# New order tables, banks and first loads in a windowed-attention and convolution encoder layer

## What was changed

The periodic tables of all five engines get another order, and several stages another bank (for instance `ga1`, `ga2` and `k` on bank 6, `q1` on bank 7, `cv2` on 5, `cv3` on 2, `tr2` on 1). `tr3` comes behind `gc1` instead of ahead of it. In the fill, `rb+1` comes behind `gv1`; x unit 0 is loaded by two DMAs and not four; the load of x unit 2 also waits for weight slice w4; GpSimd's four `dg` multiplies wait until the bank of `rb1` is released; and ScalarE executes a small Tanh before its first stage. The drain tables are as they were. A semaphore `s_table` is only counted up.

```diff
--- before.py
+++ after.py
@@ -32,33 +32,33 @@
 
 
 PE_ORDER = """
-    rb@4 cv0@0 sc02@6 cv1@1 sc10@6 cv2@2 sc11@6 sb0@0 sb1 cv3@3 k@4 pv00@5 oa0@2 v@4 ob0 pv01@5
-    gl0@1 oa1@2 tr0@5 gl1@4 ob1 sc12@6 gv0@1 oa2@2 gv1@4 pv10@5 ob2 sc20@6 pv11@5 gl2@1 sc21@6 gv2@4
-    tr1@5 sc22@6 ss0@2 gl3@3 sc30@6 gv3@1 pv20@5 sb2 ss1 ss2 sc31@6 sb3 ga0@4 pv21@5 sc32@6 ss3 q0@3
-    ga1@1 oa3@2 tr2@5 q1@0 ob3 pv30@5 q2@4 lnm@0 lnr@1 ga2@4 q3@2 pv31@5 ga3@3 gc0@2 sc00+1@6 tr3@5
-    gc1@4 gc2@2 gc3@3 sc01+1@6
+    rb@4 cv0@0 sc02@6 cv1@1 sc10@6 cv2@5 sb0@0 sc11@6 sb1 cv3@2 k@6 pv00@5 v@4 oa0@2 pv01@5 ob0
+    gl0@1 oa1@2 sc12@6 ob1 tr0@5 gl1@4 gv0@1 gv1@4 pv10@1 pv11@5 oa2@2 sc20@6 ob2 gl2@1 sc21@6 gv2@4
+    sc22@6 tr1@5 ss0@2 gl3@3 sc30@6 gv3@1 pv20@5 sc31@6 sb2 ss1 ga0@4 pv21@1 ss2 ss3 sb3 sc32@6 q0@3
+    ga1@6 tr2@1 q1@7 oa3@2 ob3 pv30@5 q2@4 lnm@0 lnr@1 ga2@6 q3@2 pv31@5 ga3@3 gc0@2 sc00+1@6 gc1@4
+    tr3@5 sc01+1@6 gc2@2 gc3@3
 """
 ACT_ORDER = """
-    gct3-1 ex01 ya0 ex02 yb0 ya1 ex10 yb1 ya2 ex11 yb2 ya3 yb3 ke ve oq0 gt0 sq0 sq1 mt0 gt1 ex12
-    oq1 ex20 oq2 gt2 ex21 mt1 ex22 sq2 gt3 ex30 sq3 ex31 gat0 ex32 qe0 gat1 mt2 qe1 qe2 oq3 ta0 gat2
-    qe3 ta1 gat3 gct0 mt3 ex00+1 ta2 gct1 gct2 ta3
+    gct3-1 ex01 ya0 ex02 yb0 ya1 ex10 yb1 ex11 ya2 yb2 ya3 ke yb3 ve sq0 gt0 oq0 mt0 ex12 gt1 oq1
+    sq1 ex20 oq2 ex21 ex22 gt2 mt1 sq2 gt3 ex30 ex31 sq3 ex32 gat0 gat1 mt2 qe0 qe1 oq3 qe2 ta0 gat2
+    qe3 ta1 gat3 gct0 ex00+1 ta2 gct1 mt3 ta3 gct2
 """
 DVE_ORDER = """
-    gcd2-1 y3-1 xn0 xn1 gcd3-1 xn2 xn3 mu01 mu02 mu10 mu11 pd00 od0 pd01 of0 od1 mu12 gu0 of1 gu1
-    pd10 od2 pd11 mu20 mu21 gu2 of2 mu22 mu30 gu3 pd20 mu31 pd21 va mu32 vb gad0 vc gad1 vd od3 td0
-    pd30 td1 of3 y0 pd31 y1 gad2 td2 gcd0 gad3 td3 y2 gcd1 mu00+1 xs+1
+    xn0 y3-1 gcd2-1 xn1 xn2 gcd3-1 xn3 mu01 mu02 mu10 pd00 mu11 od0 pd01 of0 mu12 od1 gu0 pd10 of1
+    gu1 pd11 od2 of2 mu20 gu2 mu21 mu22 pd20 gu3 mu30 mu31 pd21 va vb gad0 mu32 vc vd gad1 pd30 od3
+    td0 td1 y0 gad2 pd31 td2 y1 gcd0 gad3 td3 of3 y2 gcd1 mu00+1 xs+1
 """
 POOL_ORDER = """
-    z3-1 yp0 yp1 yp2 yp3 ma00 ma01 op0 op1 ma10 ma11 op2 ma20 ma21 op3 ma30 z0 ma31 z1 z2
+    yp0 z3-1 yp1 ma00 yp2 op0 ma01 op1 ma10 ma11 op2 yp3 ma20 ma21 op3 ma30 z0 ma31 z1 z2
 """
 SP_ORDER = """
-    ldt st0 xl2 st1 xl3 st2 R xl0+1 st3 xl1+1
+    ldt st0 xl2 st1 xl3 st2 xl0+1 R st3 xl1+1
 """
 
 
 PE_FIRST = (
     "ss0@4 ss1 ss2 ss3",
-    "rb@3 ss0@4 ss1 ss2 ss3 k@0 v@1 rb+1@6 gl0@2 gv0@5 gl1@7 gv1@0 gl2@1 gv2@2 gl3@5 gv3@3",
+    "rb@3 ss0@4 ss1 ss2 ss3 k@0 v@1 gl0@2 gv0@5 gl1@7 gv1@0 rb+1@6 gl2@1 gv2@2 gl3@5 gv3@3",
     "k@7 v@0 gl0@1 gv0@2 gl1@5 gv1@3 ss0@4 ss1 gl2@7 gv2@0 ss2 ss3 gl3@1 gv3@2 q0@5 q1@3 q2@6 q3@7 "
     "ga0@0 ga1@1 ga2@2 ga3@5 gc0@0 gc1@1 gc2@2 gc3@3")
 ACT_FIRST = (
@@ -306,9 +306,9 @@
 
 
         s_const = {n: sem("c_" + n) for n in ("ng", "dww", "cvec", "kb", "id", "id32", "sink", "fg")}
-        s_w, s_x0 = [sem("w%d" % i) for i in range(14)], [sem("x0_%d" % i) for i in range(4)]
+        s_w, s_x0 = [sem("w%d" % i) for i in range(14)], [sem("x0_%d" % i) for i in range(2)]
         s_memset, s_iota, s_dg = sem("memset"), sem("iota"), sem("dg")
-        s_identb, s_half, s_df = sem("identb"), sem("half"), sem("df")
+        s_identb, s_half, s_df, s_table = sem("identb"), sem("half"), sem("df"), sem("table")
         s_dabs, s_mask, s_esink = sem("dabs"), sem("mask"), sem("esink")
         s_etmp, s_et, s_et1 = sem("etmp"), sem("et"), sem("et_mid")
 
@@ -370,13 +370,15 @@
                         h.dma_start(out=dst, in_=src).then_inc(s_const[n], 16)
                 elif kind == "ldt":
                     if x == 0:
-                        for p in range(4):
-                            h.dma_start(out=XT[:, 2 * p:2 * p + 2, :].rearrange("p k c -> p (k c)"),
-                                        in_=xT_d[0, :, 1024 * p:1024 * p + 1024]).then_inc(s_x0[p], 16)
+                        for p in range(2):
+                            h.dma_start(out=XT[:, 4 * p:4 * p + 4, :].rearrange("p k c -> p (k c)"),
+                                        in_=xT_d[0, :, 2048 * p:2048 * p + 2048]).then_inc(s_x0[p], 16)
                     else:
                         if x >= 2:
 
                             released(h, ("rb", 0 if x == 2 else x - 1, ()))
+                        if x == 2:
+                            h.wait_ge(s_w[4], 16)
                         h.dma_start(out=x_of(x)[:, :, :].rearrange("p k c -> p (k c)"),
                                     in_=xT_d[x, :, :]).then_inc(s_xr if x == 1 else s_xt, 16)
                 elif kind == "R":
@@ -596,6 +598,8 @@
             for n, dst, src in (("id", identf, ident_d), ("id32", id32, id32_d), ("ng", ng[:], ng_d),
                                 ("dww", dww, dww_d.rearrange("p a b -> p (a b)"))):
                 a.dma_start(out=dst, in_=src).then_inc(s_const[n], 16)
+            a.wait_ge(s_memset, 1)
+            a.activation(out=SS[:, 0:1], in_=nhalf[:], func=AF.Tanh).then_inc(s_table, 1)
             for kind, x, ix, _ in act_walk:
                 stage = (kind, x, ix)
                 if kind == "et":
@@ -619,9 +623,9 @@
                     a.activation(out=esink[:], in_=esink[:], func=AF.Exp).then_inc(s_esink, 1)
                 elif kind == "sq":
                     p = ix[0]
-                    if x == 0:
-                        a.wait_ge(s_x0[p], 16)
-                    elif p == 0:
+                    if x == 0 and p % 2 == 0:
+                        a.wait_ge(s_x0[p // 2], 16)
+                    elif x and p == 0:
                         if x == 1:
                             a.wait_ge(s_xr, 16)
                         else:
@@ -991,6 +995,7 @@
                     if x == 0:
                         g.wait_ge(s_const["id32"], 16)
                         g.wait_ge(s_const["dww"], 16)
+                        released(g, ("rb", 1, ()))
                     g.tensor_tensor(out=DG[:, 4 * x:4 * x + 4, :, :].rearrange("p c m o -> p (c m) o"),
                                     in0=id32.unsqueeze(1).to_broadcast([128, 32, 32]),
                                     in1=dww[:, 32 * x:32 * x + 32].unsqueeze(2).to_broadcast([128, 32, 32]),
```

## The program it belongs to

```python
def hybrid_layer(x, norm_g, w_in, sink, dw_w, dw_b, ln_g, ln_b, w_out):
    h = rms_norm(x, norm_g)
    proj = h @ w_in                                   # 1024 x 2816
    q, k, v, g_attn, u_conv, g_conv = jnp.split(proj, SPLITS, axis=-1)
    attn = windowed_gqa(q, k, v, sink)                # 8 heads, 2 kv heads, |t-s| <= 128, ALiBi, sink
    conv = conformer_conv(u_conv, dw_w, dw_b, ln_g, ln_b)  # GLU, depthwise width 31, LayerNorm, SiLU
    mix = jnp.concatenate([attn * jax.nn.silu(g_attn), conv * jax.nn.silu(g_conv)], axis=-1)
    return x + mix @ w_out
```

## The kernel as it stood

| what | before |
|---|---|
| median of 3 | 1218.67 us (1218.59 to 1219.7) |
| profiled execution | 1218.73 us, span of its slowest core 1217.0 us |
| spans of the eight cores | 1211.0 to 1217.0 us |
| TensorE busy | 1144.4 us (94%), weight loads 553.7 us beside it |
| VectorE, ScalarE, GpSimd busy | 851.1, 699.5, 287.7 us |
| TensorE busy, 0 to 60 us | 30.8 us |
| TensorE busy, 75 to 1100 us | 1008.3 of 1025 us |
| TensorE busy, 376 to 440 us (one period is near 64 us) | 63.25 of 64 us |
| TensorE busy, 1100 us to the end | 90.3 of 117 us |
| DMA share in 15 to 75 us; in 75 to 1100 us | about 1.0; 0.40 |
| chain that ended last | PE 82%, DVE 6%, issue 5%, DMA 3%, POOL 2% |

### Its profile

The page is one execution under the profiler, slowest core; times in us unless marked ns, Lnnn a source line. Parts: engine busy times, 40 slices in busy tenths (PEclk is TensorE's granted clock), DMA queues, the critical chain, the costliest instruction groups (busy, mean ns, idle before and its releaser), DMA issues.

```text
span 1217.0 us, 28721 instructions; the slowest of 8 cores (1211.0 to 1217.0 us)
## 1 busy us (share of the span) xinstructions
PE 1144.4 (94%) x9548; PEld 553.7 (45%) x9548; DVE 851.1 (70%) x1610; ACT 699.5 (57%) x1029; POOL 287.7 (24%) x410
## 2 busy tenths in 40 slices
PE   3799999999999999999999999999999999999875
PEld 1444444444444444454444444444444444444332
DVE  4535767769576776968677695867769586777686
ACT  3436565666556466656556575565656556564662
POOL 4001131312222131222213122221312222131233
PEclk9999999999999999999999999999999999999997
DMA  9981435333453533345353434535343453514404
GB/s 215 201 148 71 109 105 143 106 121 93 139 143 102 147 105 115 98 140 143 105 143 105 133 81 144 137 106 143 105 130 84 139 143 105 144 36 141 141 2 173
DMA packets 61487, 148.60 MB, mean 122 GB/s; under 512 B 7456, under 2 KB 40480, under 8 KB 59168
## 3 DMA queue, kind: packets, MB, share of 16 engines
q1 hardware_dynamic: 58752, 138.75, 38.9%
q0 software_dynamic: 2016, 7.87, 4.0%
q10 hardware_dynamic: 576, 0.15, 0.1%
HBM read 85.66 MB, written 33.55 MB: 98 GB/s over the span
## 4 chain that ended last, share of the span: by engine, by line
PE 82%; DVE 6%; issue 5%; DMA 3%; POOL 2%; ACT 1%; DVEq 0%; POOLq 0%; SPq 0%; ACTq 0%
PE ps L442 18%; PE ps L576 18%; PE ps L431 16%; PE ps L543 10%; PE ps L493 5%; PE ps L512 5%; PE ps L523 3%; DMA sb_Wp<-w_in 2%; PE ps L484 2%; DVE sb_T L935 2%; PE ps L532 1%; POOL sb_MA L1024 1%; DVE sb_T L947 1%; PE ps L555 1%; PE ps L449 1%
## 5 line engine op out<-in xcount | busy, mean ns | idle before, releaser
L431 PE MATMUL ps<-sb_XN,sb_Wp 128*128 128x512 bf16 x1152 | 267.9, 379 | 1.4 <-DVE sb_T L941 1.3
L680 ACT ACTIVATE sb_PT<-ps 128x1024 bf16<-128x1024 f32 x188 | 191.0, 1019 | 101.5 <-PE ps L512 100.2
L442 PE MATMUL ps<-sb_XN,sb_Wp 128*128 128x512 bf16 (+1 forms) x1024 | 235.6, 374 | 0.0
L847 DVE TENSOR_TENSOR sb_PT<-sb_PT,sb_ET 128x1024 bf16<-128x1024 bf16 x192 | 143.4, 765 | 70.7 <-ACT sb_PT L680 70.7
L1024 POOL TENSOR_TENSOR sb_MA<-sb_TO,sb_SGA 128x256 bf16<-128x256 f32 x128 | 97.7, 764 | 361.0 <-DVE sb_TO L861 354.7
L431 PEld LDWEIGHTS ps<-sb_XN,sb_Wp 128*128 128x128 bf16 x1152 | 107.0, 98 | 130.1 <-issue 13.7
L442 PEld LDWEIGHTS ps<-sb_XN,sb_Wp 128*128 128x128 bf16 x1024 | 92.4, 98 | 103.0 <-issue 10.4
L955 DVE TENSOR_TENSOR sb_XTOK<-ps,sb_XTOK 128x1024 f32<-128x1024 f32 x60 | 73.4, 1223 | 92.5 <-PE ps L576 92.3
L576 PE MATMUL ps<-sb_Wo,sb_MTA 128*128 128x512 bf16 x512 | 132.7, 382 | 1.2 <-DVE sb_XT L955 0.9
L576 PE MATMUL ps<-sb_Wo,sb_MTC 128*128 128x512 bf16 x512 | 132.3, 381 | 0.0
L493 PE MATMUL ps<-sb_Wp,sb_XN 128*128 128x512 bf16 x512 | 121.7, 382 | 5.5 <-ACT sb_QT L652 5.5
(11 more groups left out here) (99 smaller groups left out, 1479.0 us busy)
## 6 DMA issues: line engine op xcount, KB each, us to landing
sb_R<-sb_HB SPq DMA_DIRECT2D x256, 135.0 KB, 3.2
sb_XT<-xT SPq DMA_DIRECT2D x15, 2048.0 KB, 9.9
sb_XTOK<-xtok SPq DMA_DIRECT2D x60, 512.0 KB, 3.8
y<-sb_XTOK SPq DMA_DIRECT2D x60, 512.0 KB, 2.7
sb_Wp<-w_in POOLq DMA_DIRECT2D x9, 512.0 KB, 30.1
sb_XT<-xT SPq DMA_DIRECT2D x4, 512.0 KB, 8.5
sb_R<-xT SPq DMA_DIRECT2D x1, 2048.0 KB, 15.9
sb_Wo<-w_out POOLq DMA_DIRECT2D x4, 512.0 KB, 25.6
```

What stands on the lines that cost most here:

```text
L431: m = t.matmul(P, lhsT=weight(kc, c0, 128), rhs=xn_of(stage[1], kc, x0, 512), start=(kc == 0), stop=(kc == KC - 1))
L442: m = t.matmul(out, lhsT=weight(kc, c0, 128), rhs=x, start=(kc == 0), stop=(kc == KC - 1))
L680: a.activation(out=PT[:, i % 2, kb, :, :], in_=PSA[:, b:b + 2, :], func=AF.Exp, scale=0.125, bias=kbias[:, kcol:kcol + 1] if edge else 0.0 ...
L847: v.tensor_tensor(out=PT[:, i % 2, kb, :, :], in0=PT[:, i % 2, kb, :, :], in1=ET[:, kb, :, :], op=ALU.mult).then_inc(s_pt, 1)
```

## Measured

Change in run time: +0.31%.

The changed kernel takes 1222.84 us (median), and the kernel before, on the same chip, 1218.63 us. The ratio is 1.0031 with a 95% interval of 1.0019 to 1.0043: it is slower by 0.3%, about 3.8 us. In some executions, of whatever kernel, one half of the chip ran slower; medians count them and ratios leave them out, so differences between kernels are taken from the ratios. The profiled execution of the changed kernel took 1223.42 us.

The account below looks back on a forecast made before the run. TensorE was taken to bound the long middle and DMA the fill, with ScalarE becoming the limit there. Gains of 8 us (middle) and 1 us (fill) took 1218.7 to 1209.7 us, range 1203 to 1218 us.

Parts of the forecast that it names:

- The step on the fill: DMA-bound fill: holding x unit 2 back brings w4 forward some 6 us; ScalarE becomes the limit, leaving 1 us of gain.
- The landing: Fill: the held-back load of x unit 2 starts at about 40 us and lands at about 52 us instead of 46.9.
- The prediction's own rival: Fill: x unit 2 lands near 60 us, delaying it about 8 us; new waits equal removed ones; 1226 us; slower 0.09.
- the gain from w4: Fill: weight slice w4 comes forward by some 6 us, most of it lost again at ScalarE, 1 us taken as gain.
- the sum: Whole kernel: 8 us from the middle plus 1 us from the fill, 9 us off 1218.7 us.
- The term for the middle: Long middle: two TensorE waits of 10.5 us go, about 2.5 us of new small waits come, leaving 8 us.
- The two waits that the prediction named: Long middle, TensorE: transpose waiting for GpSimd's gated product (5.4 us), gate projection for ScalarE's shared bank (5.1 us); both should go.
- The step on x unit 0: Fill: two larger loads of x unit 0 cost a late square, which does not end last; no size given.
- The later GpSimd multiplies: Fill: moving them later frees VectorE's root of unit 1, which does not end last; no size given.

## Review

### Why the prediction was wrong

The forecast was 1209.7 us, 9 us faster. The kernel is 3.8 us slower.

**The main cause.** The change holds the load of x unit 2 back until weight slice w4 has landed, and this made the fill longer than everything else won. In the mean of the cores the load is issued at 38.7 us where it was issued at 26.5 us, and lands at 56.3 us where it landed at 44.8 us. ScalarE works strictly in its order, and the squares of that unit stand ahead of `ke`, `ve` (the copies of k and v out of PSUM), the exponentials and two `gt` (the Tanh of the GLU gate). On the slowest core it idled 9.4 us for the load and then needed 8.9 us from the first square to the third. The third sum of squares came at 68.65 us and not at 63.2 us, and in the mean of the cores the first convolution came at 95.7 us and not at 89.0 us. With only that wait taken out, the first convolution came at 91.0 us and the kernel was level with the kernel before (ratio 0.9998, where the change has 1.0031). With the wait left in and ScalarE's squares put behind the exponentials, it came at 91.3 us (ratio 1.0016).

**The step on the fill: the right path, but two terms failed.** The prediction said that holding the load back brings w4 forward by 6 us, that x unit 2 then lands at about 52 us, that ScalarE becomes the limit, and that 1 us is gained in the end. ScalarE did become the limit. The landing and the gain failed.

The first is the landing. The prediction took 12 us for the load, from 40 to 52 us. It took 16.8 us on the slowest core (41.65 to 58.4 us) and 16.8 to 19.1 us on the eight; five more weight slices were in flight then. The same load had taken 19.6 us in the kernel before, under the same kind of contention. Behind the landing the prediction was right: the third sum came 10.2 us behind the landing on every core, so a landing at 52 us would have put it at 62.2 us, 1 us ahead of before. The prediction's own rival, a landing near 60 us that delays the fill by about 8 us, comes close to what happened: the new fill alone, with the old tables, cost 7.8 us.

The second is the gain from w4. The slice did land 6.5 us earlier (38.6 and not 45.1 us in the mean), as forecast, but nothing came of it. The matmuls that need it began at 45.4 us before and at 45.5 us after, as TensorE then waited 4.0 us for VectorE, which was still normalizing unit 1. With x unit 0 in four loads again, they began at 41.7 us. So a load in time would not have made the fill faster either: with the wait taken out, the first convolution still came 2 us later than in the kernel before.

**What the sum left out.** The wait cost more than its own length. Ahead of the late third sum TensorE sat idle for 2.6 to 3.1 us on five cores, and the sixteen matmuls of the projection behind the sums then took 4.8 to 6.5 us. On the three cores that had idled 0.3 to 0.8 us they took 3.63 us, as on every core of the kernel before and of the kernels with the wait taken out or the squares put later. On the slowest core that makes 1.3 (4.93 against 3.63 us) of the 7.7 us by which its first convolution came later (98.1 and not 90.4 us).

**The term for the middle: 8 us forecast, 2.5 us measured.** The two waits that the prediction named did go: the gate projection's (5.1 us) vanished, and the transpose's fell from 5.4 to 1.8 us on the slowest cores. A quiet period fell from 71.13 to 70.59 us, by 0.54 us of the 0.75 us of waits. (The prediction called a period 64 us long; 0.75 us was the idle time in a stretch of 64 us, and a period is 71.1 us.) Fourteen such gains would be 7.6 us, and these took most of the rest. A projection now waits 0.35 us, 13 times in all, on the slowest core; this is inside the 0.54 us. The last period grew from 71.9 to 72.4 us in the mean of the cores, and the one before it did not get shorter (71.1 and 71.2 us). And the period at the edge of the two segments grew by 1.7 us, from 68.2 to 69.9 us. Its `gl` and `gv` have 400 columns, not 512, and the new table puts `pv10` on bank 1, which `gv0` uses, with one stage between them, so that VectorE seems not to have released the bank in time. The timeline of core 3 in that period (69.8 us there), kernel after:

```profile
538.40 0.89 PE L525 MATMUL ps<-sb_VP,sb_PT 128*128 128x65 bf16 x24 [0.77 <-DVE sb_HB L846]
...
547.12 0.39 PE L514 MATMUL ps<-sb_QT,sb_KT 64*128 64x512 bf16 x2 [0.81 <-ACT sb_PT L684]
```

With the new tables and the old fill the kernel took 1216.1 us against 1219.3 us, so the tables are worth 3 us, not 8. The new waits on a projection are put down by the profile to ScalarE's `yb`; which of the stage's conditions really ends them was not tested. The bank as the reason for the 0.77 us is argued from the table and the row and was not run; the same stage of the next period, where `gl` and `gv` have 512 columns, has no wait.

**The step on x unit 0: wrong, but hidden.** The prediction said that two larger loads cost only a late square. In fact the small constant `ng`, which VectorE needs for the first root, landed 17.7 us after its issue and not 9.7 us, and unit 0 was spread at 26.9 us and not at 20.65 us on the slowest cores. This loss lay in the shadow of the held-back load: with four loads again and the wait kept, the kernel took 1224.3 us (ratio 1.0047), no better. Once the wait was gone, it counted: with both put back the first convolution came at 89.6 us, with the wait alone taken out at 91.0 us. By time the two differ by 1.0 us (ratios 0.9990 and 0.9998), which is within their intervals.

**What held.** The two steady waits were the right ones to look at, and the danger of the held-back load was named with nearly its size. The later GpSimd multiplies did free VectorE's root of unit 1: it took 5.1 us and not 8.0 us on the slowest cores. The forecast failed because the favourable landing was taken for the sum and the measured 20 us for the rival only.

### What to carry to other kernels

A load that is held back to speed up others is paid for by whoever is next in order to need it. Take its landing from a transfer of the same size under the same contention, and then follow every in-order engine that meets its data, adding the work that stands behind it. Ask as well who else holds up the stage that is to gain: here it waited for VectorE and could not use its weights earlier. When a long wait has two possible causes, take each out alone: a cause can be real and still worth nothing until the one over it is gone. A periodic table tuned for the common period can lose in the period whose sizes differ, so read the idle time of that one too.

### What the runs showed of the hardware

The constant `ng`, 7 KB issued from ScalarE's queue, landed 8.4 to 10.9 us after issue on every core of the kernels with four 512 KB loads of x unit 0, and 16.4 to 19.0 us on every core of those with two of 1 MB. With two loads, the 2 MB load of unit 1 was also issued earlier, at 1.97 and not at 3.61 us. The runs do not separate the two. The Trainium skill, page DMA: Bandwidth & Descriptors, section on queues, rings and completion order, says that each DMA engine goes round robin between its queues packet by packet. The traces agree in so far as this 7 KB transfer, on a queue of its own beside the large loads, took 9.7 or 17.7 us according to how those were issued; packet by packet they do not show it.

TensorE's clock fell after idle time. The sixteen matmuls with 288 columns behind the 4.0 us wait at 46.53 us took 4.00 us at a granted clock of 0.50; the same sixteen took 2.12 us at 1.00 in the kernel before. The granted clock by stretch, kernel after, slowest core (us, busy us of PE, PEld, DVE, ACT and POOL, PEclk, DMA share, GB/s):

```profile
30.00:45.00 15.00, 12.10 (x99) 8.30 (x100) 11.53 (x27) 2.43 (x5) 0.00 (x0) 1.00 1.05 159
45.00:60.00 15.00, 13.19 (x79) 7.59 (x82) 2.57 (x6) 1.86 (x3) 8.56 (x6) 0.77 0.97 238
60.00:75.00 15.00, 11.35 (x74) 4.74 (x74) 6.64 (x24) 10.53 (x35) 1.13 (x3) 0.89 0.96 156
...
46.53:50.50 3.97, 3.96 (x16) 2.46 (x18) 0.59 (x2) 0.41 (x1) 3.97 (x3) 0.50 0.99 264
```

In the kernel before, the clock was 0.89 between 30 and 45 us and 1.00 from there to 75 us:

```profile
30.00:45.00 15.00, 7.12 (x47) 4.99 (x47) 10.23 (x24) 1.42 (x3) 0.24 (x1) 0.89 1.02 233
45.00:60.00 15.00, 14.14 (x115) 8.20 (x113) 6.26 (x22) 10.23 (x35) 2.19 (x4) 1.00 1.03 170
60.00:75.00 15.00, 15.00 (x86) 6.72 (x84) 5.51 (x18) 5.23 (x8) 0.00 (x0) 1.00 1.03 180
```

The projection behind the third and fourth sum of squares, kernel before and kernel after, slowest cores:

```profile
63.55 3.63 PE L442 MATMUL ps<-sb_XN,sb_Wp 128*128 128x512 bf16 x16
...
69.93 4.93 PE L444 MATMUL ps<-sb_XN,sb_Wp 128*128 128x512 bf16 x16
```

Idle time was not always followed by slow matmuls: behind a wait of 3.09 us at 43.86 us the kernel before ran sixteen of them in 2.12 us. The Trainium skill, page TensorE: Matmul & The Clock Gate, part 1, says that the default state is the slower of two clocks, 1.2 and 2.4 GHz, and that activity releases the faster. The trace agrees: 0.50 is the slower of the two, and 4.00 against 2.12 us is a factor of 1.9 for the same matmuls.

A VectorE instruction was held up while GpSimd multiplied. The second step of the root of unit 1, 128 x 128 integers, takes 0.23 us in the changed kernel. In the kernel before it started during GpSimd's four `dg` multiplies, took 2.9 to 4.6 us on the eight cores and ended 0.09 us behind the last multiply on every core. The normalizing instructions ahead of it ran beside the same multiplies at 0.74 us each, as they do in the changed kernel without them. Kernel before, then kernel after:

```profile
22.68 7.56 POOL L994 TENSOR_TENSOR sb_DG<-sb_MTC 128x1024 bf16<-128x1024 f32 x4
27.00 3.34 DVE L903 TENSOR_SCALAR sb_NP<-sb_PV 128x128 int32<-128x128 int32 x1
...
33.27 0.23 DVE L907 TENSOR_SCALAR sb_NP<-sb_PV 128x128 int32<-128x128 int32 x1
```

The early Tanh moved ScalarE's table load of 1.28 us from 7.65 us, where it followed the first data, to 3.70 us, where nothing waited for it. The Trainium skill, page ScalarE: Activation LUTs, section What ACT_TABLE_LOAD costs, gives about 1283 ns, and the trace agrees. No run here leaves the Tanh out alone; in the changed kernel the chain goes through later loads, so that nothing is seen of the gain.
